# The first value projection fed from input that the host has turned, with the norm's row factor applied behind PSUM

## The chip, the cores and the metric

One core of a Trainium2 chip runs the kernel; the other cores of the chip are idle. The metric is the device time of one execution in microseconds (us), lower is better. A number of the kernel is the median of several executions. Beside them stands one execution with the hardware profiler on, whose own time is given with its span.

## What is computed

A two-layer transformer block is followed by a second block; only the head of the first layer matters here. `x` has 512 rows (tokens) and 1024 columns. The first layer begins with a norm and one wide projection:

```
def rmsnorm(x, g):
    x32 = x.astype(jnp.float32)
    y = x32 * lax.rsqrt(jnp.mean(x32 * x32, axis=-1, keepdims=True) + EPS)
    return y.astype(x.dtype) * g
...
        u = rmsnorm(h, norm_pre[i])
...
    proj = h @ w_in
```

Here `h @ w_in` is `u @ dil_w_in`, with 1024 x 10240 weights: queries, keys and values of three groups of heads, and a gate. The values of the first eight heads are columns 6144 to 6655. Since the norm multiplies row t by one number r(t) and column c by g(c), `u @ w` is the same as `r(t) * ((x * g) @ w)` row by row.

## The kernel before

**Tiling.** Tokens stand in four tiles of 128 rows (`NT` = 4), the 1024 input columns in eight chunks of 128 (`KC` = 8). TensorE multiplies with the contraction along its 128 partitions, so the input of a product must stand turned: `xh` and `xl` are [128, chunk, 512 tokens]. Precision is kept by splitting each operand into a rounded part (hi) and a remainder (lo); each 128x128 by 128x512 block then takes three products, hi*hi, hi*lo, lo*hi (L1132).

**Weights.** They come in pieces of two chunks by 512 columns (512 KB) through four slots of `raw_ring`, issued by SP's queue (L1084). ScalarE rounds a piece into `hi_ring` (L2189), GpSimd subtracts that from the raw piece into `lo_ring` (L2541), and raises the semaphore `lowered`, for which TensorE waits at the first block of the piece. SP issues piece p when piece p - 4 has been lowered. A panel of 512 output columns takes four pieces, in two steps of two pieces; in a step TensorE goes through four PSUM banks b = 0 to 3, 12 products each (`mac(s, b)`), so a panel is 96 products of 512 columns. For a value panel in tile form the turned input is the stationary operand and the weights move; bank b holds the 128 rows of tile b. For a rope panel (queries, keys) the weights are stationary and all 512 tokens move, so it needs the whole input from its first product on.

**Order of work.** The program is a list of jobs written at build time (class `Plan`); each engine walks the whole list in order and does its share of each job. An engine therefore does its parts strictly in the order of the list. `norm_input` (L221) writes the head of the list by hand:

1. `norm_square n` (ScalarE, L2282): sum of squares of tile n; `norm_scale n` (VectorE L1622 the mean, GpSimd L2549 the power -1/2); `norm_make n` (VectorE L2055): x times factor times gain into one of two buffers.
2. `norm_tile n` (TensorE, L1145): eight 128x128 transposes into two banks, 4 and 5 for even n, 6 and 7 for odd n; ScalarE rounds them into `xh` (L2272), and `lower n` (VectorE, L1617) writes `xl` and frees the banks.
3. `round_to k` and `lower_to k`: ScalarE and GpSimd go up to piece k of the weights.

On TensorE this gives: turn 0, turn 1, mac(0,0), turn 2, mac(0,1), turn 3, mac(0,2), mac(0,3), then the four macs of step 1, and then the first rope panel. ScalarE copies each finished bank of the value panel to SBUF (L2199). `settled` makes every engine wait for the large constants.

**Loads at the start.** SP's queue: the identity (64 KB), tile 1 of x, piece 0, tile 3 of x, pieces 1 to 3, the other constants (1.7 MB), the parameters. ScalarE's queue: tile 0 of x, the gain row spread over 128 partitions, tile 2 of x. Tiles of x and the gain row are 128 rows of 4 KB, a piece of weights is 256 rows of 2 KB; each is 512 KB.

Of the kernel before, what the change touches and what calls it, by code (L numbers as in the profile page):

```python
# [9 lines left out]
P = 128  # L10
D = 1024
S = 512
NT = S // P
KC = D // P
KP = 2
PIECE = KP * 512
RAW = 4
# [28 lines left out]
for _name, _n in (("ident", P), ("exchange", P), ("cos", S), ("sin", S), ("mask_first", 384), ("mask_band", 512),  # L46
                  ("mask_causal", 512), ("mask_16", P), ("mask_limit", P), ("onehot", 640)):
    CONSTS[_name] = (_at, _at + _n)
    _at += _n
# [35 lines left out]
VALUE_LEAD, HEAD_RATIO = 3, 2.0  # L85

# [6 lines left out]
class Plan:  # L93
# [41 lines left out]
    def panel(self, kind, w, c0, cols, form, at=(), K=KC, src="x", k_first=0, halves=1, after=(), base=0, late=((),) * 4,  # L135
              wide=(), look=(2, 2, 2), look_at=(0, 0, 0), order=None, needs=None, ready=None, per=2):
        parted = src in ("x", "hidden")
# [83 lines left out]
def norm_input(plan):  # L221

    needs = [(), (), (), ()]
    main = plan.panel("v", "dil_w_in", 6 * D, 512, "tile", at=(0,), look_at=(3, 0), needs=needs)

    def tile(n):
        plan.job("norm_make", n)
        plan.tile_parts("norm_tile", n)

    def lower(n):  # L230
        plan.job("lower", n, 4 + 2 * (n % 2))
        needs[n] = plan.parts[n]

    plan.job("norm_square", 0, None)
    plan.job("norm_scale", 0)
    plan.job("norm_square", 1, None)
    plan.job("round_to", 1)
    tile(0)
    plan.job("norm_scale", 1)
    plan.job("norm_square", 2, None)  # L240
    plan.job("lower_to", 1)
    plan.job("round_to", 2)
    tile(1)
    lower(0)
    plan.job("norm_scale", 2)
    plan.job("norm_square", 3, None)
    plan.job("lower_to", 2)
    next(main)
    tile(2)
    lower(1)  # L250
    plan.job("norm_scale", 3)
    plan.job("round_to", 3)
    next(main)
    tile(3)
    lower(2)
    plan.job("round_to", 4)
    plan.job("lower_to", 4)
    next(main)
    lower(3)
    next(main)  # L260
# [572 lines left out]
def program(nc, I, out):  # L833
    ctx = ExitStack()
    with ctx:  # L835
# [44 lines left out]
        x_landed = [sem(f"x_landed{n}") for n in range(NT)]  # L880
        gain_landed, first_gain_landed, row_landed = sem("gain_landed"), sem("first_gain_landed"), sem("row_landed")
# [120 lines left out]
        sources = {"x": (xh, xl), "hidden": (hidden_hi, hidden_lo), "qm": (qmT,), "qa": (qaT,), "y": (yT,)}  # L1002
# [60 lines left out]

        def sync_program(SP):
            SP.dma_start(consts[:, 0:P], I["consts"][:, 0:P]).then_inc(ident_landed, 16)
            SP.dma_start(x[:, 1, :], I["x"][P:2 * P, :]).then_inc(x_landed[1], 16)
            for p, q in enumerate(pieces):
                if p == 1:
                    SP.dma_start(x[:, 3, :], I["x"][3 * P:4 * P, :]).then_inc(x_landed[3], 16)
                if p == RAW:  # L1070
# [1722 lines left out]
```

## Time and profile before

| quantity | value |
| --- | --- |
| median of 3 runs | 2173.25 us (2172.35 to 2174.26) |
| the profiled execution's own time | 2173.11 us |
| its span | 2171.3 us |
| instructions in the span | 26673 |
| busy share: TensorE, VectorE, ScalarE, GpSimd | 97%, 44%, 40%, 39% |
| first instruction of TensorE's matrix unit | 9.47 us |
| first product of the value panel, first product of the next panel | 14.15 us, 42.42 us |

The span is that of the profiled execution, from its first to its last recorded instruction; its own time includes 1.8 us around it. Times inside the span are counted from its start. In a timeline row the columns are start, duration, engine, line, operation, what is written from what, how many instructions are merged, and in brackets the idle time of that engine before the row and what ended it. SPq and ACTq are the queues that issue transfers.

### The profile page before, as it was taken

To read this page: it belongs to the slowest core of one execution; us is meant where nothing else is said; L and a number is where in the kernel's file an instruction comes from. 1 tells how busy PE (TensorE), PEld (TensorE's weight loads), DVE (VectorE), ACT (ScalarE), POOL (GpSimd) and SP (SyncE) were. 2 spreads that over 40 slices of the span, in tenths; PEclk is the share of its full clock that TensorE was granted. 3 is DMA by queue.
4 is the path that set the end of the run, shared out by engine and by line. 5 is a ranking of instruction groups with operands and counts; after the bars stand their busy time and mean duration, and the time that the engine had idled before them with its cause. 6 is when DMAs were issued, how large, how long until landed. Compare 5 with 4: busy or idle time off the path is not lost. (4 is left out here: it accounts for less than half of the span.)

```text
span 2171.3 us, 26673 instructions
## 1 busy us (share of the span) xinstructions
PE 2098.5 (97%) x10336; PEld 1676.8 (77%) x10336; DVE 952.8 (44%) x1642; ACT 865.3 (40%) x1769; POOL 841.0 (39%) x447
## 2 busy tenths in 40 slices
PE   7999999999999999999999999999999899999998
PEld 6888898877768767679778888787775479888886
DVE  2454535634455575653441711267666532111212
ACT  4654546655454565543331232333332233221321
POOL 4423233323333424353544445344343152444443
PEclk9999999999999999999999999999999899999999
DMA  6322223223452212142443334232344242323331
GB/s 223 87 63 85 78 85 102 76 91 90 163 186 64 88 49 78 50 126 78 122 131 97 97 89 120 70 109 86 109 153 136 78 155 69 98 97 97 97 97 58
DMA packets 130204, 218.67 MB, mean 101 GB/s; under 512 B 8712, under 2 KB 58552, under 8 KB 129872
## 3 DMA queue, kind: packets, MB, share of 16 engines
q1 hardware_dynamic: 111728, 171.78, 26.0%
q0 software_dynamic: 8096, 28.93, 4.1%
q10 hardware_dynamic: 10256, 16.26, 2.2%
q8 instruction: 84, 1.38, 0.3%
q14 instruction: 40, 0.33, 0.1%
HBM read 198.29 MB, written 18.04 MB: 100 GB/s over the span
## 5 line engine op out<-in xcount | busy, mean ns | idle before, releaser
L2541 POOL TENSOR_TENSOR lo_ring<-raw_ring,hi_ring 128x1024 fp32r<-128x1024 f32 (+1 forms) x288 | 695.5, 2437 | 1000.1 <-ACT hi_ring L2189 999.9
L1132 PE MATMUL bank<-xh,hi_ring 128*128 128x512 f32 (+1 forms) x1568 | 608.8, 388 | 1.4 <-POOL lo_ring L2541 0.7
L1132 PE MATMUL bank<-xh,lo_ring 128*128 128x512 f32 (+1 forms) x1568 | 592.4, 378 | 0.0
L1132 PE MATMUL bank<-xl,hi_ring 128*128 128x512 f32 (+1 forms) x1568 | 591.1, 377 | 0.0
L2189 ACT CAST hi_ring<-raw_ring 128x1024 fp32r<-128x1024 f32 (+1 forms) x288 | 288.1, 1045 | 420.4 <-PE bank L1132 396.8
L1132 PEld LDWEIGHTS bank<-xh,hi_ring 128*128 128x128 f32 x1568 | 296.1, 189 | 63.6 <-issue 11.3
L1132 PEld LDWEIGHTS bank<-xh,lo_ring 128*128 128x128 f32 x1568 | 295.4, 188 | 56.0
L1132 PEld LDWEIGHTS bank<-xl,hi_ring 128*128 128x128 f32 x1568 | 296.2, 189 | 52.2 <-issue 1.9
L1132 PE MATMUL bank<-hi_ring,xh 128*128 128x512 f32 (+1 forms) x512 | 208.9, 408 | 5.9 <-POOL lo_ring L2541 2.4
L1132 PE MATMUL bank<-hi_ring,xl 128*128 128x512 f32 (+1 forms) x512 | 201.2, 393 | 0.0
L1132 PE MATMUL bank<-lo_ring,xh 128*128 128x512 f32 (+1 forms) x512 | 200.8, 392 | 0.0
L2203 ACT COPY arena<-bank 32x512 f32<-32x512 f32 x256 | 148.1, 579 | 64.8 <-DVE arena L1555 62.0
L1561 DVE SCALAR_TENSOR_TENSOR arena<-arena,bank 128x512 f32<-128x512 f32 x44 | 30.2, 687 | 252.3 <-ACT arena L2220 252.3
L1132 PEld LDWEIGHTS bank<-hi_ring,xh 128*128 128x128 f32 x512 | 105.0, 205 | 30.2 <-issue 9.5
L1132 PE MATMUL bank<-lo_ring,hidden_hi 128*128 128x512 f32 x320 | 126.9, 396 | 0.0
L1132 PE MATMUL bank<-hi_ring,hidden_hi 128*128 128x512 f32 x320 | 126.9, 396 | 0.0
L1132 PE MATMUL bank<-hi_ring,hidden_lo 128*128 128x512 f32 x320 | 126.8, 396 | 0.0
L1580 DVE SCALAR_TENSOR_TENSOR x<-bank,x 128x512 f32<-128x512 f32 x40 | 27.6, 691 | 225.3 <-PE bank L1132 225.2
L1132 PEld LDWEIGHTS bank<-hi_ring,xl 128*128 128x128 f32 x512 | 104.9, 205 | 17.9
L1132 PEld LDWEIGHTS bank<-lo_ring,xh 128*128 128x128 f32 x512 | 105.4, 206 | 15.6 <-issue 0.2
L2549 POOL TENSOR_TENSOR small<-small,minus_half 128x1 f32<-128x1 f32 (+2 forms) x48 | 40.3, 839 | 145.3 <-DVE small L1622 119.1
L1555 DVE TENSOR_TENSOR arena<-bank,consts 128x512 f32<-128x512 f32 x64 | 44.0, 687 | 91.1 <-PE bank L1132 89.9
(289 smaller groups left out, 2647.6 us busy)
## 6 DMA issues: line engine op xcount, KB each, us to landing
raw_ring<-in_ffn_w_in SPq DMA_DIRECT2D x176, 256.0 KB, 3.2
raw_ring<-in_dil_w_in SPq DMA_DIRECT2D x80, 512.0 KB, 3.6
raw_ring<-in_ffn_w_out SPq DMA_DIRECT2D x44, 512.0 KB, 3.7
raw_ring<-in_diff_w_in SPq DMA_DIRECT2D x32, 512.0 KB, 3.7
raw_ring<-in_w_in SPq DMA_DIRECT2D x32, 512.0 KB, 3.6
arena<-scratch_heads POOLq DMA_DIRECT2D x4, 1584.0 KB, 13.7
scratch_gates<-arena ACTq DMA_DIRECT2D x24, 256.0 KB, 2.0
arena<-scratch_gates POOLq DMA_DIRECT2D x24, 256.0 KB, 5.4
```

Of the source, the lines that this page charges most:

```text
L1132: ins = T.matmul(bank[pb][:, cols if p.form == "feature" else slice(0, p.cols)], lhsT, rhs, start=(k == 0 and m == 0 and half != 1), stop= ...
L1555: V.tensor_tensor(rope_a[:, o % 2, :], psum, const("cos"), ALU.mult).then_inc(cosed, 1)
L1561: V.scalar_tensor_tensor(ff_e[:, o, :], ff_e[:, o, :], 1.0, psum, ALU.add, ALU.mult).then_inc(drained[o], 1)
L1580: V.scalar_tensor_tensor(dst, psum, 0.25 if p.kind == "down" else 0.5, dst, ALU.mult, ALU.add).then_inc(drained[o], 1)
L2189: A.copy(split_home(q)[0][:, 0:q.kq * q.n], raw_ring[:, p % RAW, 0:q.kq * q.n]).then_inc(rounded, 1)
L2203: ins = A.copy(rope_b[32 * quad:32 * quad + 32, o % 2, :], psum[32 * (quad ^ 1):32 * (quad ^ 1) + 32, :])
L2541: G.tensor_tensor(lo, raw_ring[:, p % RAW, 0:q.kq * q.n], hi.bitcast(F32), ALU.subtract).then_inc(lowered, 1)
L2549: G.tensor_tensor(dst, dst, minus_half[:, 0:dst.shape[-1]], ALU.pow).then_inc(made_, 1)
```

## The change

The host hands in x a second time, turned (`x_turned`, 1024 x 512), and puts the gain of the first norm into eight columns beside the identity, where chunk k has its 128 gains in column k. The turned input arrives in four transfers of two chunks (512 KB each, `given_landed`), the first, third and fourth at the head of ScalarE's queue, the second on SP's. ScalarE multiplies each chunk by its gain and rounds it, VectorE computes the same product less the rounded one (`given_pair`). The first value panel takes these as its operands and waits for `given_lowered` chunk by chunk in its first block of each step; it no longer needs the norm. Its banks are multiplied by the row factor when ScalarE copies them out. The first two pieces of weights are lowered by VectorE, the others by GpSimd as before.

The norm of the tiles, their transposes and their splits all stay, since the later panels need them; they are moved behind. TensorE's order becomes mac(0,0), mac(0,1), mac(0,2), turn 0, mac(0,3), turn 1, mac(1,0), turn 2, mac(1,1), turn 3, mac(1,2), mac(1,3), rope. Tile 0 of x, the gain row and tile 2 go behind the three turned transfers on ScalarE's queue; tile 1 stands behind piece 2 and tile 3 behind piece 3 on SP's. The diff, without the declaration of the semaphores, the arrays of the host, and two lines that name the new source:

```
 
 def norm_input(plan):
 
-    needs = [(), (), (), ()]
-    main = plan.panel("v", "dil_w_in", 6 * D, 512, "tile", at=(0,), look_at=(3, 0), needs=needs)
-
-    def tile(n):
-        plan.job("norm_make", n)
+    main = plan.panel("v", "dil_w_in", 6 * D, 512, "tile", at=(0,), src="given", look_at=(3, 0), needs=((),) * NT)
+
+    def split(n):
+        plan.job("round_to", n)
+        plan.job("lower_to", n)
+
+    def square(n):
+        plan.job("norm_square", n, None)
+
+    def turn(n):
         plan.tile_parts("norm_tile", n)
-
-    def lower(n):
         plan.job("lower", n, 4 + 2 * (n % 2))
-        needs[n] = plan.parts[n]
-
-    plan.job("norm_square", 0, None)
+
+    plan.job("given_pair", 0)
+    split(1)
+    plan.job("given_pair", 1)
+    split(2)
+    plan.job("given_pair", 2)
+    plan.job("given_pair", 3)
+    next(main)
+    square(0)
     plan.job("norm_scale", 0)
-    plan.job("norm_square", 1, None)
-    plan.job("round_to", 1)
-    tile(0)
+    split(3)
+    next(main)
+    square(1)
+    plan.job("norm_make", 0)
     plan.job("norm_scale", 1)
-    plan.job("norm_square", 2, None)
-    plan.job("lower_to", 1)
-    plan.job("round_to", 2)
-    tile(1)
-    lower(0)
+    split(4)
+    next(main)
+    turn(0)
+    square(2)
+    plan.job("norm_make", 1)
     plan.job("norm_scale", 2)
-    plan.job("norm_square", 3, None)
-    plan.job("lower_to", 2)
     next(main)
-    tile(2)
-    lower(1)
+    turn(1)
+    square(3)
+    plan.job("norm_make", 2)
     plan.job("norm_scale", 3)
-    plan.job("round_to", 3)
     next(main)
-    tile(3)
-    lower(2)
-    plan.job("round_to", 4)
-    plan.job("lower_to", 4)
+    turn(2)
+    plan.job("norm_make", 3)
     next(main)
-    lower(3)
-    next(main)
+    turn(3)
     plan.job("settled")
     return main
 
...
         w_idx = small[:, 192:208]
         m_max, m_den, s_max, s_den = small[:, 16:24], small[:, 24:40], small[:, 56:60], small[:, 40:56]
         sel_at = [0, P, 3 * P, 6 * P]
-        sources = {"x": (xh, xl), "hidden": (hidden_hi, hidden_lo), "qm": (qmT,), "qa": (qaT,), "y": (yT,)}
+        given = arena[:, after_rope:after_rope + KC * S].rearrange("p (k n) -> p k n", k=KC)
+        given_lo = wide_ring[:, 2:4].rearrange("p a b c -> p (a b c)").rearrange("p (k n) -> p k n", k=KC)
+        sources = {"given": (hidden_hi[:, 0:KC], given_lo), "x": (xh, xl), "hidden": (hidden_hi, hidden_lo), "qm": (qmT,), "qa": (qaT,), "y": (yT,)}
         blocks_of = {0: [[(0, 0)], [(1, 0), (2, 1)], [(3, 1), (4, 2)], [(5, 2), (6, 3)]], 1: [[(i, i)] for i in range(NT)]}
         spans_of = {0: [(0, 128), (128, 256), (384, 256), (640, 256)], 1: [(128 * i, 128) for i in range(NT)]}
 
...
         def ready_value(name_value):
             return made[name_value[0]], name_value[1]
 
+        def give(queue, i):
+            src = I["x_turned"][2 * i * P:(2 * i + 2) * P, :].rearrange("(k p) n -> p k n", p=P)
+            queue.dma_start(given[:, 2 * i:2 * i + 2, :], src).then_inc(given_landed[i], 16)
+
         def sync_program(SP):
-            SP.dma_start(consts[:, 0:P], I["consts"][:, 0:P]).then_inc(ident_landed, 16)
-            SP.dma_start(x[:, 1, :], I["x"][P:2 * P, :]).then_inc(x_landed[1], 16)
+            early = P + KC
+            SP.dma_start(consts[:, 0:early], I["consts"][:, 0:early]).then_inc(ident_landed, 16)
             for p, q in enumerate(pieces):
                 if p == 1:
+                    give(SP, 1)
+                if p == 3:
+                    SP.dma_start(x[:, 1, :], I["x"][P:2 * P, :]).then_inc(x_landed[1], 16)
+                if p == RAW:
                     SP.dma_start(x[:, 3, :], I["x"][3 * P:4 * P, :]).then_inc(x_landed[3], 16)
-                if p == RAW:
-                    SP.dma_start(consts[:, P:], I["consts"][:, P:]).then_inc(consts_landed, 16)
+                    SP.dma_start(consts[:, early:], I["consts"][:, early:]).then_inc(consts_landed, 16)
                     SP.dma_start(params[:, :], I["params"]).then_inc(consts_landed, 16)
                 if p >= RAW:
                     old = pieces[p - RAW]
...
                         rings = [raw_ring[:, q % RAW, 0:piece.kq * piece.n]]
                     rings = [r.rearrange("p (k n) -> p k n", k=piece.kq) for r in rings]
                     for kk in range(piece.kq):
+                        if p.src == "given" and b == 0:
+                            T.wait_ge(given_lowered, k + 1)
                         if p.form == "feature":
                             w = [tile(r[:, kk, :], b) for r in rings]
                             if len(src) == 1:
...
                         consume(panels[steps[a[0]].panel], a[1])
                 elif kind == "rope_end":
                     rope_rest(*pending.pop())
+                elif kind == "given_pair":
+                    for k in (2 * a[0], 2 * a[0] + 1):
+                        hi, lo = [r[:, k, :] for r in sources["given"]]
+                        V.wait_ge(given_rounded, k + 1)
+                        V.scalar_tensor_tensor(lo, given[:, k, :], const("first_gain")[:, k:k + 1], hi.bitcast(F32), ALU.mult, ALU.subtract).then_inc(given_lowered, 1)
+                elif kind == "lower_to" and a[0] <= FIRST_LOWERED:
+                    p = a[0] - 1
+                    q = pieces[p]
+                    V.wait_ge(rounded, q.split + 1)
+                    hi, lo = [r[:, 0:q.kq * q.n] for r in split_home(q)]
+                    V.tensor_tensor(lo, raw_ring[:, p % RAW, 0:q.kq * q.n], hi.bitcast(F32), ALU.subtract).then_inc(lowered, 1)
                 elif kind == "norm_scale":
                     n = a[0]
                     mean_of((norm_rstd[:, 4 + n:5 + n], norm_ss[:, 4 + n:5 + n]), D, squared, job.n + 1, meaned)
...
                 if p.kind == "gate":
                     A.wait_ge(filled[o], p.use[o])
                     A.activation(tile_gate(o, p.at[1]), psum, ACT.Tanh, scale=0.5).then_inc(gate_tanhed, 1)
+                elif p.kind == "v" and p.at[0] == 0:
+                    A.wait_ge(rstd_made, o + 1)
+                    A.wait_ge(filled[o], p.use[o])
+                    A.activation(VV[:, 0, o, :], psum, ACT.Copy, scale=norm_rstd[:, 4 + o:5 + o]).then_inc(drained[o], 1)
                 elif p.kind == "v":
                     A.wait_ge(filled[o], p.use[o])
                     A.copy(VV[:, p.at[0] % 2, o, :], psum).then_inc(drained[o], 1)
...
             for job in jobs:
                 kind, a = job.kind, job.at
                 if kind == "begin":
+                    for i in (0, 2, 3):
+                        give(A, i)
                     A.dma_start(x[:, 0, :], I["x"][0:P, :]).then_inc(x_landed[0], 16)
                     A.dma_start(gain_row[:, :], I["rows"][0, ROWS["pre0"][0]:ROWS["pre0"][1]].partition_broadcast(P)).then_inc(first_gain_landed, 16)
                     A.dma_start(x[:, 2, :], I["x"][2 * P:3 * P, :]).then_inc(x_landed[2], 16)
                     A.wait_ge(halves_set, 1)
                     A.activation(square_tmp[:, 0:36], minus_half[:, :], ACT.Square).then_inc(table_loaded, 1)
                     A.wait_ge(table_loaded, 1)
+                elif kind == "given_pair":
+                    if a[0] == 0:
+                        A.wait_ge(ident_landed, 16)
+                    A.wait_ge(given_landed[a[0]], 16)
+                    for k in (2 * a[0], 2 * a[0] + 1):
+                        A.activation(sources["given"][0][:, k, :], given[:, k, :], ACT.Copy, scale=const("first_gain")[:, k:k + 1]).then_inc(given_rounded, 1)
                 elif kind == "round_to":
                     splits(a[0])
                 elif kind == "settled":
...
                     p = seen.n
                     seen.up()
                     q = pieces[p]
-                    if q.parted:
+                    if q.parted and q.split >= FIRST_LOWERED:
+                        if q.split == FIRST_LOWERED:
+                            G.wait_ge(lowered, FIRST_LOWERED)
                         G.wait_ge(rounded, q.split + 1)
                         hi, lo = [r[:, 0:q.kq * q.n] for r in split_home(q)]
                         G.tensor_tensor(lo, raw_ring[:, p % RAW, 0:q.kq * q.n], hi.bitcast(F32), ALU.subtract).then_inc(lowered, 1)
```

`FIRST_LOWERED` is 2. `chunks(a["norm_pre"][0])` fills the gain columns on the host, and `parted = src in ("x", "hidden", "given")` makes the new source use both parts of the weights.

## Rows read from the trace of the kernel before

**Rows 1.** The page, busy time and share of the span by engine.

```profile
PE 2098.5 (97%) x10336; PEld 1676.8 (77%) x10336; DVE 952.8 (44%) x1642; ACT 865.3 (40%) x1769; POOL 841.0 (39%) x447
```

**Rows 2.** Timeline of TensorE's matrix unit, 0 to 43 us.

```profile
9.47 3.90 PE L1145 MATMUL bank<-consts,arena 128*128 128x128 f32 x16 [9.47 <-DVE arena L2055]
14.15 0.77 PE L1132 MATMUL bank<-hi_ring,xh 128*128 128x512 f32 x1 [0.79 <-POOL lo_ring L2541]
...
18.11 0.79 PE L1132 MATMUL bank<-hi_ring,xh 128*128 128x512 f32 x1 [1.06 <-POOL lo_ring L2541]
...
20.83 1.76 PE L1145 MATMUL bank<-consts,arena 128*128 128x128 f32 x8
22.35 0.47 PE L1132 MATMUL bank<-hi_ring,xh 128*128 128x512 f32 x1
...
25.20 1.03 PE L1145 MATMUL bank<-consts,arena 128*128 128x128 f32 x8
25.99 0.48 PE L1132 MATMUL bank<-hi_ring,xh 128*128 128x512 f32 x1
...
42.42 0.39 PE L1132 MATMUL bank<-xh,hi_ring 128*128 128x512 f32 x1
```

**Rows 3.** Issues on the two hardware queues in the timeline, 0 to 2 us.

```profile
0.75 0.41 ACTq L2383 DMA_DIRECT2D x<-in_x  x1
...
1.67 0.45 ACTq L2385 DMA_DIRECT2D x<-in_x  x1
...
1.18 0.42 SPq L1066 DMA_DIRECT2D x<-in_x  x1
1.66 0.43 SPq L1084 DMA_DIRECT2D raw_ring<-in_dil_w_in  x1
```

**Rows 4.** Transfers of these issues in turn: issuer, count, size, us from issue to landing.

```profile
x<-in_x ACTq DMA_DIRECT2D x1, 512.0 KB, 3.7
...
x<-in_x ACTq DMA_DIRECT2D x1, 512.0 KB, 8.3
...
x<-in_x SPq DMA_DIRECT2D x1, 512.0 KB, 6.4
...
raw_ring<-in_dil_w_in SPq DMA_DIRECT2D x1, 512.0 KB, 8.8
```

**Rows 5.** Queues (q10 ScalarE's, q1 SP's), packets, MB, share: 8-8.5, 9.5-10, 12-13 us.

```profile
q10 hardware_dynamic: 34, 0.14, 67.7%
q1 hardware_dynamic: 32, 0.07, 38.8%
...
q10 hardware_dynamic: 4, 0.00, 0.5%
...
q1 hardware_dynamic: 214, 0.41, 105.0%
```

**Rows 6.** Timeline of VectorE, ScalarE and GpSimd, 8 to 38 us.

```profile
8.04 1.29 DVE L2055 SCALAR_TENSOR_TENSOR arena<-x,small,gain_row 128x1024 f32<-128x1024 f32 x1 [2.13 <-DMA gain_row<-in_rows]
10.52 1.05 ACT L2189 CAST hi_ring<-raw_ring 128x1024 fp32r<-128x1024 f32 x1 [1.70 <-DMA raw_ring<-in_dil_w_in]
...
15.37 1.09 ACT L2282 ACTIVATE arena<-x 128x1024 f32<-128x1024 f32 x1
...
25.83 1.08 ACT L2272 CAST xh<-bank 128x512 fp32r<-128x512 f32 x2 [1.67 <-PE bank L1145]
...
26.45 1.29 DVE L1617 TENSOR_TENSOR xl<-bank,xh 128x512 fp32r<-128x512 f32 x2 [2.51 <-ACT xh L2272]
...
33.01 4.75 POOL L2541 TENSOR_TENSOR lo_ring<-raw_ring,hi_ring 128x1024 fp32r<-128x1024 f32 x2 [2.69 <-ACT hi_ring L2189]
```

**Rows 7.** Groups over the whole span, forms apart: count, busy, mean ns, idle before.

```profile
L2444 ACT ACTIVATE xh<-bank,small 128x512 fp32r<-128x512 f32 x8 | 5.3, 687 | 9.0 <-PE bank L1449 9.0
...
L1771 DVE SCALAR_TENSOR_TENSOR xl<-bank,small,xh 128x512 fp32r<-128x512 f32 x8 | 5.8, 748 | 3.6 <-ACT xh L2444 3.4
L1704 DVE TENSOR_TENSOR arena<-arena 128x1024 f32<-128x1024 f32 x4 | 4.9, 1219 | 0.7 <-issue 0.7
```

More of the change, by code:

```diff
@@ L45 @@
 _at = 0
-for _name, _n in (("ident", P), ("exchange", P), ("cos", S), ("sin", S), ("mask_first", 384), ("mask_band", 512),
+for _name, _n in (("ident", P), ("first_gain", KC), ("exchange", P), ("cos", S), ("sin", S), ("mask_first", 384), ("mask_band", 512),
                   ("mask_causal", 512), ("mask_16", P), ("mask_limit", P), ("onehot", 640)):
@@ L85 @@
 VALUE_LEAD, HEAD_RATIO = 3, 2.0
+FIRST_LOWERED = 2
 Job = namedtuple("Job", "kind at n use")
@@ L136, in panel @@
               wide=(), look=(2, 2, 2), look_at=(0, 0, 0), order=None, needs=None, ready=None, per=2):
-        parted = src in ("x", "hidden")
+        parted = src in ("x", "hidden", "given")
         pi, n = len(self.panels), self.count["panel", kind]
@@ L880, in program @@
         x_landed = [sem(f"x_landed{n}") for n in range(NT)]
+        given_landed, given_rounded, given_lowered = [sem(f"given_landed{n}") for n in range(KC // 2)], sem("given_rounded"), sem("given_lowered")
         gain_landed, first_gain_landed, row_landed = sem("gain_landed"), sem("first_gain_landed"), sem("row_landed")
@@ L2776 @@
                            a["diff_lambda_q1"][0], a["diff_lambda_k1"][0], a["diff_lambda_q2"][0], a["diff_lambda_k2"][0]])[None]
-    given = {"x": a["x"][0], "mem": a["mem_2"][0], "mem_turned": a["mem_2"][0].T, "consts": shape_constants(), "params": params, "rows": rows,
+    consts = shape_constants()
+    lo, hi = CONSTS["first_gain"]
+    consts[:, lo:hi] = chunks(a["norm_pre"][0])
+    given = {"x": a["x"][0], "x_turned": a["x"][0].T, "mem": a["mem_2"][0], "mem_turned": a["mem_2"][0].T, "consts": consts, "params": params, "rows": rows,
              "dil_w_in": a["dil_w_in"][0], "dil_w_out": a["dil_w_out"][0],
```

## The prediction

> **What bounds the kernel now.** I read the page first. TensorE is busy 97% of the span [rows 1], and no other engine comes near. A change that takes no product away can only gain where TensorE stands still or runs at half speed. I then read its timeline from the start, which shows both. Its first instruction comes at 9.47 us, after loading, square, mean, power and scaling of tile 0. The first product comes at 14.15, and a gap of 1.06 stands before the one at 18.11, where the second weight piece was not lowered. From there it runs without a gap, but until 22.35 the matrix unit is at its lower clock: six products take 2.72 us (18.11 to 20.83), eight transposes 1.52 (20.83 to 22.35). Afterwards eight transposes take 0.79 (25.20 to 25.99), and 72 products 16.43 (25.99 to 42.42), 0.228 us each. 512 columns in 0.228 us are close to 2.4 GHz, in some 0.43 us they are 1.2 GHz; I take 0.43 for a product at the lower clock. At 42.42 the next panel begins [rows 2]. So the head is the only place that the change touches. Of the 42.42 us the products and turns at the upper clock need 96 x 0.228 + 4 x 0.79 = 25.1 us. The other 17.4 are start, gaps and half speed; something of those is the prize.
>
> What the change must beat is loading. The issues come 0.4 us apart at the head of each queue [rows 3]. ScalarE's first 512 KB land 3.7 us after issue, at 4.4; SP's second transfer lands at 1.18 + 6.4 = 7.6, its third at 1.66 + 8.8 = 10.5, ScalarE's third at 1.67 + 8.3 = 10.0 [rows 4]. While both queues have work, they advance descriptor by descriptor: 34 against 32 packets in half a microsecond, but 0.14 against 0.07 MB, because x has 4 KB rows and a weight piece 2 KB rows. Both together, or SP's alone, move some 0.41 MB per us [rows 5].
>
> **The change part by part.** *Landing.* The first turned chunks stand where tile 0 of x stood: 4.4 us. Piece 0 is second on SP's queue, where tile 1 landed at 7.6; its neighbour now has equal rows, so I take 7.3. The second turned transfer follows on SP's queue, beside the third and fourth on ScalarE's, all with 2 KB rows: two times 0.52 MB at 0.41 MB per us are 2.6 us, so it lands near 9.9. Piece 1 is fourth. Now ScalarE's queue holds tile 0, gain row and tile 2, with 4 KB rows, and piece 1 gets a third of the bytes: 0.52 / 0.137 = 3.8 us, 13.7. If it shared evenly it would be 9.9 + 2.6 = 12.5. These are the bounds; I take 13.1, in the middle. The tiles of x and the gain row land from 12 to 20 us.
>
> *Splitting.* A chunk of turned input costs ScalarE 0.69 and VectorE 0.75 us, by the same pair of operations elsewhere in this kernel (read from PSUM there, from SBUF here; a tenth either way moves nothing); a weight piece costs VectorE 1.22, by a subtraction of the same shape in SBUF [rows 7], and ScalarE 1.05 [rows 6], where GpSimd takes 2.38 (4.75 for two) [rows 6]. Piece 0: 7.3 + 1.05 + 1.22 = 9.6, and its two chunks of input are ready by then, from 4.4 + 2 x 0.69 + 0.75 = 6.5. So the first products start at about 9.7, not 14.15. They last six times 0.43, to 12.3. Piece 1: 13.1 + 1.05 + 1.22 = 15.4; with the delays of the semaphores I take 15.5. **TensorE stands still from 12.3 to 15.5.** The gap of 1.06 has become 3.2, and the second six products start 2.6 us earlier than their counterpart at 18.11, not 4.4.
>
> *The clock.* Before, the lower clock lasted for 4.2 us of unbroken work after the last gap (18.11 to 22.35) [rows 2]. I take as much from 15.5: to 19.7, which is 10 products. Left are 96 - 16 = 80 products at the upper clock: 80 x 0.228 = 18.2 us, and four turns at 0.79 = 3.2. Without a wait the panel would end at 19.7 + 18.2 + 3.2 = 41.1 us, 1.3 before 42.42. Three of the four turns ran at the lower clock before [rows 2], which is part of what this version gains.
>
> *The turns.* This is where I expect it to be given back. A turn used to find its tile made long before. In the new list `lower n` stands ahead of `norm_make n + 1` on VectorE, so after turn n has started, ScalarE must round and VectorE lower both banks before the next tile is made. From the last turn before: start 25.20, rounding begins 25.83, lowering lasts from 26.45 to 27.74 [rows 2, 6]; VectorE begins its next operation about 0.1 before the end of the last, then `norm_make` takes 1.29 [rows 6]: 28.93 and a delay of 0.05, which is 3.8 us after the turn's start. TensorE has one turn and one mac of 12 products between, 0.79 + 2.74 = 3.5. Stall: 0.3 before turn 1 and 0.3 before turn 2. Before turn 3 it is worse, since ScalarE has in its list between the rounding of tile 1 and that of tile 2 the square of tile 3 (1.15 with its read), two weight pieces of the next panel (2 x 0.95 in a row) and now the copy of bank 0 with its factor (0.55): it begins to round tile 2 at 0.63 + 1.0 + 1.15 + 1.9 + 0.55 = 5.2 us after turn 1 starts, where turn 2, started at 3.8, could be rounded from 4.4. That 0.8 is added to the 0.3: 1.1 before turn 3. Together 1.7 us.
>
> *At no cost:* the eight chunks of turned input on ScalarE and VectorE lie under loading and under the products of step 0 (chunks 4 to 7 are wanted near 29 us). The factor on the way out is in the copy (0.69 for 0.58); only bank 0 counts, above. Its wait for `rstd_made` is for a value some 10 us old; behind it the queue holds only the rounding of tile 2. GpSimd lowers pieces 2 and 3 by 24 us, 5 us ahead of step 1, and loses two pieces of work. Of the queues' tails: constants land about 5 us later (2.1 MB more at 0.41 MB per us), before `settled` needs them, and so do pieces 4 and 5, at 26 to 28 us, when ScalarE can only take them after step 0 at 28. Their lowering then ends near 37.4 against 37.8 before [rows 6]; they are wanted at 42.8. If that cover were gone (a landing after 31 us), each microsecond would first delay tile 2's rounding and so turn 3.
>
> *Sum.* 41.1 + 1.7 = 42.8 against 42.42: the next panel starts 0.4 later. What follows is bound by TensorE and shifts as a whole. The profiled execution took 2173.1, near the median of 2173.25; 2173.1 + 0.4 = **2173.5 us**. This measurement can tell about 0.2%, some 4.3 us, from no change, so I call it the same.
>
> Between the last byte and the landing, the trace shows little: ScalarE's queue still moved four packets after 9.5, and its last transfer landed at 10.0, so under 0.5 us [rows 4, 5]. The Trainium skill (DMA: Bandwidth & Descriptors, Anatomy of one DMA, a fit for transfers issued by GpSimd) puts most of a fixed 2 us there, for the receipt of the write. By that piece 1 would land some 1.5 us later, and the time would be an estimated 2175.0; this trace does not agree, and the case would lie inside the slow rival below.
>
> **The rivals.** *Early landing.* Piece 1 gets through before tile 0 and the gain row take their share. If it lands at 11.0 us, everything from 15.5 on moves by 2.1: 2171.4; if the turns also find their tiles in time, another 1.7: 2169.7. For it: the share of a queue is set only where the other has descriptors ready, and SP's alone moves 0.41 MB per us [rows 5], so any hole between ScalarE's transfers helps piece 1. Against it: six transfers up to piece 1 are 3.1 MB, 7.7 us at 0.41 MB per us; with the first landing at 4.4 after at least 1.3 us of moving, that is 10.8 at the soonest, with nothing moved of tile 0. Only early landing, no stall and a clock that rises a microsecond sooner, all three, would pass 4.3.
>
> *Late landing and a late clock: slower.* Its place is piece 1's landing, and it decides from 12.7 us on, because each microsecond after that is one at the end. If all three 4 KB transfers go first (1.57 MB at 0.41 MB per us from 9.9 on: 13.7) and piece 1 has most of its bytes behind them, it lands near 15.8, which adds 2.7: 2176.2. After 4 to 6 us of standing still between two groups of six products, the clock may also rise later than 4.2 us after; at half speed for three more microseconds it loses 1.5: 2177.7, slower by 0.2%. For it speaks the small share of SP's queue beside 4 KB rows [rows 5]; against it that even a third of the bytes brings piece 1 in by 13.7.
>
> *No stall at the turns.* If only the turn chain is wrong, 2171.8. For it: VectorE's and ScalarE's operations overlap better than single rows show. *The change does nothing for the end*, because the next panel is held by its own pieces at 42 us: 2173. Pieces at 37.4 speak against it.
>
> **How the numbers follow.** My forecast, 2172.4 to 2174.8, has 0.45. Early landing has 0.20, no stall 0.13, late landing or clock 0.17, nothing 0.05. The range reaches from 2170.0 (most of the early case) to 2176.6 (most of the late case) and leaves out less than two in ten. Over 0.2% faster, under 2168.9, needs all gains together: 0.08. Over 0.2% slower needs the whole slow rival: 0.06. Within: 0.86.
>
> **What would show it.** First product at 9.7; a gap of about 3 us in the first mac, ended by VectorE's lowering of piece 1; upper clock from about 19.7; gaps before turns 1, 2 and 3 of 0.3, 0.3 and 1.1, ended by VectorE L2055's counterpart; the first rope product at 42.8. It is wrong if the gap in the first mac is under 1 us or over 5, if TensorE never waits for a made tile, or if gaps appear after the head that were not there.

## The result, and the profile of the changed kernel

| | kernel before | changed kernel |
| --- | --- | --- |
| median of 17 runs each | 2170.86 us (2168.82 to 2174.57) | 2176.22 us (2171.94 to 2186.31) |
| ratio of changed to before | | 1.0026 (95% interval 1.0017 to 1.0034) |
| first profiled execution | 2173.11 us | 2186.31 us |
| first product of the value panel | 14.15 us | 9.45 us |
| first product of the next panel | 42.42 us | 45.80 us |

The change costs 0.26%, about 5.4 us. In the first profiled execution of each the first product of the panel comes 4.7 us sooner, as it should, and the panel still ends 3.4 us later. TensorE's timeline of the changed kernel (start, duration, engine, line, operation, operands, count, idle time before and what ended it) answers to [rows 2]:

```profile
9.45 0.77 PE L1150 MATMUL bank<-hi_ring,hidden_hi 128*128 128x512 f32 x1 [9.45 <-DVE lo_ring L2069]
...
15.32 0.80 PE L1150 MATMUL bank<-hi_ring,hidden_hi 128*128 128x512 f32 x1 [2.97 <-DVE lo_ring L2069]
...
21.42 0.40 PE L1150 MATMUL bank<-hi_ring,wide_ring 128*128 128x512 f32 x1
...
28.96 1.09 PE L1163 MATMUL bank<-consts,arena 128*128 128x128 f32 x8
...
32.81 1.09 PE L1163 MATMUL bank<-consts,arena 128*128 128x128 f32 x8
...
39.26 1.09 PE L1163 MATMUL bank<-consts,arena 128*128 128x128 f32 x8 [2.55 <-DVE arena L2084]
...
45.80 0.40 PE L1150 MATMUL bank<-xh,hi_ring 128*128 128x512 f32 x1
```

Two holes stand there: 2.97 us inside the first block, ended by VectorE's lowering of piece 1, and 2.55 us before the last turn, ended by VectorE's making of tile 3. The second is the one to look into. ScalarE's timeline of the changed kernel has the cast of piece 1, when it has landed:

```profile
12.97 1.04 ACT L2218 CAST hi_ring<-raw_ring 128x1024 fp32r<-128x1024 f32 x1 [2.15 <-DMA raw_ring<-in_dil_w_in]
```
VectorE's timeline has the makings of the four tiles, in order:

```profile
18.73 3.40 DVE L2084 SCALAR_TENSOR_TENSOR arena<-x,small,gain_row 128x1024 f32<-128x1024 f32 x1 [0.74 <-POOL small L2592]
...
27.63 1.28 DVE L2084 SCALAR_TENSOR_TENSOR arena<-x,small,gain_row 128x1024 f32<-128x1024 f32 x1
...
31.48 1.27 DVE L2084 SCALAR_TENSOR_TENSOR arena<-x,small,gain_row 128x1024 f32<-128x1024 f32 x1
...
35.96 3.25 DVE L2084 SCALAR_TENSOR_TENSOR arena<-x,small,gain_row 128x1024 f32<-128x1024 f32 x1
```
GpSimd's has the lowerings that stand beside the first and the last of them:

```profile
18.65 2.39 POOL L2584 TENSOR_TENSOR lo_ring<-raw_ring,hi_ring 128x1024 fp32r<-128x1024 f32 x1
...
33.41 4.71 POOL L2584 TENSOR_TENSOR lo_ring<-raw_ring,hi_ring 128x1024 fp32r<-128x1024 f32 x2
```

The same instruction, the making of a tile, takes 1.28 us twice and 3.40 and 3.25 us twice. Each long one began while GpSimd was lowering a piece: the first 0.08 us after GpSimd's start, and it ended at 22.13, which is 1.09 after GpSimd's end at 21.04; the last began 0.2 us into the second of GpSimd's two lowerings and ended at 39.21, again 1.09 after that lowering ended at 38.12. It looks as if VectorE stood still until GpSimd was through. In this profile of the kernel before all four took 1.28 to 1.29.

The heads are as far apart as the medians, but the first pair of profiles does not show it. Both kernels were profiled three times in all. The product at which the spacing falls from 0.43 to 0.23 us marks the rise from 1.2 to 2.4 GHz:

| execution | holes in the head, us | rise of the clock | next panel starts |
| --- | --- | --- | --- |
| before, 1st | 0.79, 1.06 | 22.35 | 42.42 |
| before, 2nd | 0.77 | 18.3 | 39.85 |
| before, 3rd | 0.67 | 17.5 | 39.51 |
| changed, 1st | 2.97, 2.55 | 21.4 | 45.80 |
| changed, 2nd | 3.06, 2.56 | 21.6 | 45.99 |
| changed, 3rd | 3.05, 2.55 | 18.6, low again 39.0 to 42.4 | 46.14 |

The mean starts are 40.6 and 46.0 us: 5.4 apart, as are the medians of the table above; in a second batch of runs the medians were 3.5 apart, with an interval from 0.9 to 5.9. The profile on which the prediction rests shows the kernel before with a late clock and with a hole of 1.06 us that the other two do not have, 1.8 us above its mean. After the head, the two kernels run alike. The first profiled execution of the changed kernel is 13.2 us longer than that of before, and 9.8 of this lie behind the head, where the granted clock differs. Stages of the same work in both, the kernel before first (stretch, length, busy time and count of the engines, granted clock, DMA share, GB/s):

```profile
42.42:750.00 707.58, 691.65 (x3673) 570.93 (x3672) 344.51 (x534) 375.71 (x877) 249.59 (x128) 1.00 0.32 98
750.00:1000.00 250.00, 235.76 (x1224) 184.32 (x1223) 155.05 (x329) 129.54 (x325) 87.30 (x49) 0.99 0.23 70
...
1500.00:1800.00 300.00, 280.75 (x1269) 193.78 (x1269) 175.05 (x324) 93.68 (x202) 102.96 (x72) 0.97 0.37 118
```
The same stages of the changed kernel, each from the same instruction on:

```profile
45.80:753.40 707.60, 690.27 (x3672) 569.87 (x3671) 344.49 (x533) 375.62 (x877) 249.30 (x128) 1.00 0.31 98
753.40:1007.50 254.10, 239.91 (x1224) 187.32 (x1223) 155.13 (x329) 129.57 (x325) 87.21 (x49) 0.97 0.23 69
...
1507.50:1813.20 305.70, 285.93 (x1269) 199.06 (x1269) 175.44 (x324) 93.68 (x202) 102.70 (x72) 0.95 0.36 116
```

708 us at full clock take the same time to a tenth. Where the granted clock is 0.02 lower, a stage of 250 us takes 4.1 more and one of 300 takes 5.7. In the changed kernel's second profile (2175.72 us) the same two stages, from the same product to the same product, took 248.2 and 300.3 us, and in the third profile of the kernel before 252.8 and 295.1. These falls of the clock come and go between executions of one kernel; they make the spread of the runs, not the difference of the kernels.

### The profile page after: what moved, and what is told of

Read it like the earlier page. It is cut to its first block and busy times, and to the rows that moved or that the text cites. A ratio compares the mean times of both kernels' runs of the same rounds, so it can differ in the third digit from the quotient of the medians.

```text
span 2184.5 us, 26699 instructions
## 1 busy us (share of the span) xinstructions
PE 2106.3 (96%) x10336; PEld 1682.8 (77%) x10336; DVE 966.0 (44%) x1652; ACT 870.1 (40%) x1777; POOL 832.6 (38%) x445
## 5 line engine op out<-in xcount | busy, mean ns | idle before, releaser
L2584 POOL TENSOR_TENSOR lo_ring<-raw_ring,hi_ring 128x1024 fp32r<-128x1024 f32 x286 | 687.5, 2426 | 1006.2 <-ACT hi_ring L2218 1006.1
L1150 PE MATMUL bank<-hi_ring,xh 128*128 128x512 f32 (+1 forms) x480 | 195.3, 407 | 5.4 <-issue 2.2
L1150 PE MATMUL bank<-hi_ring,xl 128*128 128x512 f32 (+1 forms) x480 | 188.2, 392 | 0.0
L1150 PE MATMUL bank<-lo_ring,xh 128*128 128x512 f32 (+1 forms) x480 | 187.9, 391 | 0.0
L1150 PE MATMUL bank<-hi_ring,hidden_hi 128*128 128x512 f32 x352 | 141.8, 403 | 12.4 <-DVE lo_ring L2069 12.4
L1150 PE MATMUL bank<-lo_ring,hidden_hi 128*128 128x512 f32 x352 | 141.1, 401 | 0.0
L1150 PEld LDWEIGHTS bank<-hi_ring,xh 128*128 128x128 f32 x480 | 98.6, 205 | 27.5 <-issue 10.8
L1150 PEld LDWEIGHTS bank<-hi_ring,xl 128*128 128x128 f32 x480 | 98.6, 205 | 16.4
L1150 PEld LDWEIGHTS bank<-lo_ring,xh 128*128 128x128 f32 x480 | 98.9, 206 | 14.4 <-issue 0.2
L2592 POOL TENSOR_TENSOR small<-small,minus_half 128x1 f32<-128x1 f32 (+2 forms) x48 | 40.2, 838 | 156.2 <-DVE small L1640 127.4
L1150 PEld LDWEIGHTS bank<-hi_ring,hidden_hi 128*128 128x128 f32 x352 | 67.2, 191 | 29.1 <-issue 9.4
```

What stands on the lines that cost most here:

```text
L1150: ins = T.matmul(bank[pb][:, cols if p.form == "feature" else slice(0, p.cols)], lhsT, rhs, start=(k == 0 and m == 0 and half != 1), stop= ...
L2584: G.tensor_tensor(lo, raw_ring[:, p % RAW, 0:q.kq * q.n], hi.bitcast(F32), ALU.subtract).then_inc(lowered, 1)
L2592: G.tensor_tensor(dst, dst, minus_half[:, 0:dst.shape[-1]], ALU.pow).then_inc(made_, 1)
```

## The experiments

Two theories stood for the hole before the last turn: VectorE waits for GpSimd's instruction to end, or the order of the lists makes the tile late. The hole in the first block was put down to the landing of piece 1. For each run the text gives the head, which the profile shows to 0.1 us, and the ratio to the kernel before, whose interval is about 0.1% wide to either side, 2 us.

**GpSimd and ScalarE go on to the next panel's pieces one block later.**

```
-    main = plan.panel("v", ..., src="given", look_at=(3, 0), ...)
+    main = plan.panel("v", ..., src="given", look_at=(3, 1), ...)
```

> One value only: ScalarE and GpSimd go on to pieces 4 and 5 at the second block of step 1, not at the first. Theory (VectorE's making of tile 3 took 3.25 us instead of 1.28 because it waited for GpSimd's lowering of piece 5 to end): with GpSimd idle then, it takes 1.28 us, the gap before the last turn falls from 2.55 us to under 0.7 (ScalarE's two casts also leave the way of tile 2's rounding), and the next panel starts near 43.8 us instead of 45.8. Rival (the order of the lists alone makes the gap, VectorE is slow for its own reasons): the making stays above 3 us and the panel starts after 45.

VectorE's timeline in this run, the making of tile 3:

```profile
33.13 1.28 DVE L2084 SCALAR_TENSOR_TENSOR arena<-x,small,gain_row 128x1024 f32<-128x1024 f32 x1
```
And GpSimd's, the lowering of pieces 4 and 5:

```profile
33.41 5.61 POOL L2584 TENSOR_TENSOR lo_ring<-raw_ring,hi_ring 128x1024 fp32r<-128x1024 f32 x2 [2.19 <-ACT hi_ring L2218]
```

The making takes 1.28 us, the hole is gone but for 0.1 us, and the next panel starts at 41.01 instead of 45.80. Median 2172.74, ratio 1.0009 (0.9999 to 1.0018), against 1.0026 and, in the second batch, 1.0016 for the changed kernel; the intervals touch, so that it is the head which shows the gain. Now VectorE came first, by 0.28 us, and GpSimd's two lowerings took 5.61 us instead of 4.71: it is GpSimd that stood still, for 0.9. In every profile here in which the two starts lie more than 0.06 us apart, it is the one that starts second that waits. The theory of VectorE and GpSimd holds. Of the 4.8 us, 2.55 are the hole, 0.8 a piece 1 that landed sooner in this execution (its hole was 2.12), and about 1.5 the clock, which rose at 17.6, 3.0 us after work resumed, instead of 6.1. The last two are not put down to the edit, which leaves the transfers and the first block as they were; why piece 1 landed sooner here is open.

**The makings ahead of the lowering of the tile before.**

```
     split(4)
+    plan.job("norm_make", 1)
     next(main)
-    turn(0)
     square(2)
-    plan.job("norm_make", 1)
     plan.job("norm_scale", 2)
+    turn(0)
     next(main)
...
```

> The makings of tiles 1, 2 and 3 stand ahead of the lowering of the tile before in VectorE's list. Theory (the turns wait since a tile is only made after the last one was turned, rounded and lowered): all three gaps go (0.1, 0.3, 2.55 us in the changed kernel), and the next panel starts near 42.9 us, about 0.5 after the kernel before. Rival (the turns are held by the squares and factors of the tiles, whose rows now land late): a gap of about a microsecond or more stays before some turn.

No turn waits any more. In the list of waits of this run, TensorE's only waits in the head are for lowered pieces (waited for, us in total, times, longest):

```profile
PE bank L1150 <- DVE lo_ring L2069: 12.7, 2, 9.6
```

The squares and factors of tiles 2 and 3 also moved ahead of a turn by this edit. The next panel starts at 41.79, 1.1 earlier than expected, although the hole for piece 1 was 3.12 us and the granted clock was 0.50 from 16.4 to 19.8, after a rise at 15.9. Median 2172.26, ratio 1.0000 (0.9989 to 1.0010). The makings of tiles 0 and 1 still ran into a lowering (3.42 and 3.39 us), at no cost, since TensorE came later. Tile 3 is made at 30.4 here, before GpSimd begins with pieces 4 and 5. So this edit takes away the collision as well as the order and cannot tell them apart; the run before can, since it left the order alone and the order cost nothing there.

**The second turned transfer on ScalarE's queue.**

```
-                if p == 1:
-                    give(SP, 1)
...
-                    for i in (0, 2, 3):
+                    for i in (0, 1, 2, 3):
```

> The second turned transfer moves from SP's queue to ScalarE's, ahead of the third and fourth, so that piece 1 of the weights stands third on SP's queue. Theory (TensorE's 2.97 us gap inside its first block is the landing of piece 1, at 12.9 us): piece 1 lands near 9.9 to 10.5, the gap falls below 0.7, and the next panel starts 2.3 to 2.9 us earlier than in the changed kernel, near 43.1. Rival (rounding and lowering of the turned chunks on ScalarE and VectorE are as late): the gap stays above 1.5 us. Rival on the clock: it rises at about 21 us whatever starts earlier, then only half of the 2.6 us is gained.

Piece 1 lands by 10.0 and the hole in the first block is gone. The head ends at 43.18, 2.6 earlier and as expected, but not by the expected sum: the first product comes 0.8 later, the clock has risen at 14.5 instead of 21.4 (which refutes the rival on the clock), and new holes of 1.42 and 0.25 us open. TensorE's timeline of this run, the turns 0, 1 and 3:

```profile
22.18 1.09 PE L1161 MATMUL bank<-consts,arena 128*128 128x128 f32 x8 [1.42 <-DVE arena L2082]
26.33 1.09 PE L1161 MATMUL bank<-consts,arena 128*128 128x128 f32 x8 [0.25 <-DVE arena L2082]
...
36.63 1.09 PE L1161 MATMUL bank<-consts,arena 128*128 128x128 f32 x8 [2.55 <-DVE arena L2082]
```

TensorE is now early at the first turn, whose tile was made from 18.70 on and took 3.42 us, again behind a lowering of GpSimd's that began at 18.64. That collision was there in the changed kernel too (18.73, 3.40 us) and cost nothing, because TensorE was late itself. The making of tile 1 shows the wait by another length: it began at 24.69, 0.5 us before the end of a lowering, and took 1.58 us, again ending 1.09 after that end. Median 2174.20, ratio 1.0011 (0.9999 to 1.0022).

**Both edits.** The makings ahead and the transfer moved.

> The two edits of the runs before together. If they are independent, the next panel starts near 40.2 us, 2.2 before the kernel before and 5.6 before the changed one, and the median is about 2 us under that of the kernel before. Rival (the squares of the tiles now hold the turns, since the tiles of x land at 12 to 20 us): it starts after 41.5.

The next panel starts at 40.95, later than the 40.2 expected, and no gain of 2 us shows in the median; the rival, a start after 41.5, did not come either. The first making again takes 3.43 us and the second 3.40, each behind a lowering of GpSimd's; the first turn waits 1.99 us. Behind this hole the clock falls (stretch, length, busy, granted clock, DMA share, GB/s):

```profile
12.90:19.50 6.60, 6.60 (x30) 1.00 1.05 423
...
23.00:26.40 3.40, 3.40 (x9) 0.50 0.97 368
```

The engine was busy in both stretches; in the second it made 9 products in 3.40 us where it had made 30 in 6.60, and the row gives half clock, by an estimate from these two rows about 1.7 us lost. Median 2171.03, ratio 1.0000 (0.9989 to 1.0012).

**VectorE lowers all four pieces of the first panel.** On top of both edits:

```
-FIRST_LOWERED = 2
+FIRST_LOWERED = 4
```

> The kernel with both edits (makings ahead, second turned transfer on ScalarE's queue), and VectorE lowers all four pieces of the first panel instead of two. Theory (a making of 3.4 us is one that waits for GpSimd's 2.4 us lowering that began just before it): with GpSimd idle, all four makings take 1.28 us, the gap of 1.99 us before the first turn falls to under 0.5, and the next panel starts near 39 us, against 40.95 with both edits alone. Rival (the first making is slow for another reason, or the gain row that lands at 18.3 us holds it anyway): the gap stays above 1.5 us.

VectorE's timeline of this run:

```profile
19.27 1.28 DVE L2082 SCALAR_TENSOR_TENSOR arena<-x,small,gain_row 128x1024 f32<-128x1024 f32 x1
20.53 1.21 DVE L2067 TENSOR_TENSOR lo_ring<-raw_ring,hi_ring 128x1024 fp32r<-128x1024 f32 x1
22.19 1.28 DVE L2082 SCALAR_TENSOR_TENSOR arena<-x,small,gain_row 128x1024 f32<-128x1024 f32 x1 [0.45 <-POOL small L2590]
```
TensorE's, the first turn and the start of the next panel:

```profile
20.60 1.09 PE L1161 MATMUL bank<-consts,arena 128*128 128x128 f32 x8 [0.35 <-DVE arena L2082]
...
38.20 0.40 PE L1148 MATMUL bank<-xh,hi_ring 128*128 128x512 f32 x1
```

With GpSimd out of the way each of the four makings takes 1.27 or 1.28 us, although VectorE has 2.4 us of work more, and the first turn waits 0.35. Of the 2.75 us gained on the run before, 1.6 are this hole, and most of the rest is the fall of the clock, which did not come here. The next panel starts at 38.20, the earliest of the comparable heads, 2.4 before the mean of the kernel before and 7.8 before the changed one. Median 2168.56 against 2170.48 for the kernel before in this batch. The ratio, 0.9998 (0.9986 to 1.0010), does not tell the two apart.

**Transposes of the identity while TensorE waits for data.** On top of that:

```
                 if kind == "begin":
                     T.wait_ge(ident_landed, 16)
+                    for _ in range(32):
+                        T.transpose(tile(bank[7], 0), ident, ident)
```

> As the run before, and TensorE makes 32 transposes of the identity into an unused bank while it waits for the first data, from 3.6 us on. Theory (half speed after the start costs the head 1.5 to 6 us, depending on when the clock rises, and work before the first product lets it rise earlier): products run at the upper clock from the first or nearly so, and the next panel starts 1 to 3 us earlier, at 36 to 38. Rival (the rise comes at a time of its own, whatever the engine did): the same start as in the run before, give or take its spread.

The products run at the upper clock from the first, and nothing is gained. TensorE's timeline of this run:

```profile
9.92 0.50 PE L1148 MATMUL bank<-hi_ring,hidden_hi 128*128 128x512 f32 x1 [0.78 <-DVE lo_ring L2069]
12.38 0.50 PE L1148 MATMUL bank<-hi_ring,hidden_hi 128*128 128x512 f32 x1 [0.80 <-DVE lo_ring L2069]
20.72 1.09 PE L1161 MATMUL bank<-consts,arena 128*128 128x128 f32 x8 [1.04 <-DVE arena L2084]
```

A faster engine comes to each piece sooner and waits for it: 0.78, 0.80 and 1.04 us. The first turn starts at 20.72, where it started at 20.60 in the run before, and the next panel at 38.33. The data set the pace here, not the clock. Median 2168.55, ratio 0.9992 (0.9980 to 1.0004). The expectation of 1 to 3 us was wrong. The rival named the right start for a wrong reason, since the clock did rise earlier after work of TensorE.

**The same transposes in the kernel before.**

> The kernel before, with only the 32 transposes of the identity ahead. If half speed costs it what the other theory says (it ran at half speed until 22.35 us), the next panel starts 2 to 4 us earlier than 42.42, near 39; and then the change with all mends has less than 3 us over it. Rival: no difference, 42.4.

Next panel at 42.07; there are holes of 0.92 us before the second turn, 1.52 before the first product and 2.33 before the second piece (GpSimd's lowering of piece 1 took 3.44 us, as in the first profile of the kernel before), and the clock was at half again from 18.3 to 21.7. Median 2172.36, ratio 1.0018 (1.0005 to 1.0031). The rival holds: no gain, if anything a loss.

**VectorE lowers the first two pieces in the kernel before.** This is one part of the change alone, by the same lines as in its diff.

> The kernel before, with only one part of the change: VectorE lowers the first two pieces. Theory: the gaps of 0.79 and 1.06 us before the first and the second piece shrink to nothing, since 1.22 us stand for 2.36 and 3.46; the next panel starts about 1.5 us earlier, near 41. Rival (VectorE is then late with the makings and lowerings of the tiles): no gain.

Next panel at 40.83, within the spread of the kernel before (39.5 to 42.4). The lowering of piece 0 now stands ahead of the making of tile 1 on VectorE, and the second turn waits 3.04 us for it; what the pieces gain, the turns give back. Median 2169.45, ratio 1.0001 (0.9991 to 1.0010). The rival holds.

**Both kernels again.** Unchanged, for their heads in further profiles.

> The changed kernel once more, to see its head in a second profile. Theory (the gaps of the head belong to the kernel, the time at which the clock rises does not): first product at 9.4 to 9.6 us, a gap of 2 to 3.5 us inside the first block and one of 2 to 3 us before the last turn again; the rise of the clock anywhere from 13 to 22 us, and with it the next panel from 42.5 to 46. The median is 3 to 6 us above that of the kernel before.

> The kernel before once more. Theory: the same gaps of 0.79 and 1.06 us, but the clock's rise, at 22.35 us in the first profile, comes earlier in others; then the next panel starts between 39 and 42.4 us, and the distance between the kernels is larger than the 3.4 us of the first pair of profiles. Rival: 42.4 again, and the rest of the difference of the medians lies behind the head.

> The kernel before a third time, with the same theories: gaps of 0.79 and 1.06 us as ever, the next panel from 39 to 42.4 us as the clock has it.

> The changed kernel a third time, with the same theories: the gaps stay, the next panel starts from 42.5 to 46 us as the clock has it.

They gave the table of the section above. The changed kernel's median in this batch was 2175.53, ratio 1.0016 (1.0004 to 1.0027). Its holes agree to 0.1 us in all three profiles; the rise of the clock does not. In the kernel before, the hole of 1.06 us before the second piece is no fixed part of it either. The making of tile 2 on VectorE and GpSimd's lowering of piece 1 begin side by side there. In the first profile:

```profile
14.55 1.28 DVE L2055 SCALAR_TENSOR_TENSOR arena<-x,small,gain_row 128x1024 f32<-128x1024 f32 x1 [0.78 <-POOL small L2549]
...
14.60 3.46 POOL L2541 TENSOR_TENSOR lo_ring<-raw_ring,hi_ring 128x1024 fp32r<-128x1024 f32 x1
```
And in the second:

```profile
14.50 3.51 DVE L2055 SCALAR_TENSOR_TENSOR arena<-x,small,gain_row 128x1024 f32<-128x1024 f32 x1 [0.78 <-POOL small L2549]
...
14.55 2.39 POOL L2541 TENSOR_TENSOR lo_ring<-raw_ring,hi_ring 128x1024 fp32r<-128x1024 f32 x1
```

VectorE leads by 0.05 us both times, and once GpSimd is held and once VectorE; the third profile is like the second (14.46, 3.52 us). When the two begin within 0.05 us of each other, their recorded starts do not tell who waits. It matters for TensorE: a held lowering delays piece 1 and opens the hole of 1.06 us, a held making of tile 2 opens none.

The third execution of the changed kernel shows that the long hole can have a price of its own (stretch, length, busy, granted clock, DMA share, GB/s):

```profile
39.00:42.40 3.40, 3.40 (x11) 0.51 0.75 255
42.50:46.00 3.50, 3.50 (x17) 1.00 0.01 6
```

From 0.9 us behind the hole of 2.55 us TensorE ran at 1.2 GHz for 3.4 us, with 11 instructions in that time where the next 3.5 us have 17. The first two profiles do not have it.

## Why the prediction was right and where it was wrong

The measured median lies in the range, 2.7 us above the central value, and that is in part luck. The sum and the range rest on 2173.1 us for the kernel before, near its median of three runs; the median of 17 was 2170.86. As a difference, the forecast was 0.4 us longer, within 3.1 shorter and 3.5 longer; measured were 5.4, outside of it, and 3.5 in the second batch, at its edge. The call "the same" was too sure: the loss is 0.26%, with 0.2% still inside its interval, and slower had been given 0.06.

*First product, step Splitting:* 9.7 expected, 9.45 to 9.60 measured. *Piece 1, step Landing:* 13.1 expected, cast from 12.97 on; the hole was 3.0 for 3.2. The bounds of 12.5 and 13.7, from the sharing of the two queues, held here; the tenth of a microsecond is luck, since 13.1 was their middle, and in the run that moved only GpSimd's work piece 1 came 0.8 sooner. A landing 1.5 us later than 13.1, as the Trainium skill's 2 us behind the last byte would have it (DMA: Bandwidth & Descriptors, Anatomy of one DMA, a fit for transfers issued by GpSimd), did not come.

*The clock:* 4.2 us of half speed after the hole were expected, by one execution of the kernel before. Measured were 6.1, 6.0 and 3.1, in the kernel before 4.2, 1.3 and 0.6 after the start of the second piece. A single profile gave a number to something that varies by several microseconds. This step should have had bounds from 0 to 6 us, and the reference head a band of its own: 42.42 was 1.8 above the mean of three.

*The turns:* the step that failed. The order of the list was priced at 0.3, 0.3 and 1.1 us. The first two holes were too small to be listed (turns 1 and 2, at 28.96 and 32.81, start 0.1 us after the product before them would have let them), and the third was 2.55. The chain of waits was read rightly: turn 1 starts 3.79 us after turn 0, for 3.8 expected, and the rounding of tile 2 begins 5.2 us after turn 1 starts, as expected. What was wrong is the duration of `norm_make` beside a GpSimd lowering. It was taken at 1.29 us from a row where GpSimd was idle, and it took 3.25. With 1.28 for it the third hole would have been 0.6 us, by an estimate from the rows above; the other 2.0 are the wait for GpSimd. The run that moved GpSimd's work showed that wait by itself.

The trace of before held the clue, in a row that the prediction did not use: GpSimd's 3.46 us, shown above, for a lowering that takes 2.38. The Trainium skill (SBUF — State Buffer, Who interferes with whom) has the rule: VectorE and GpSimd share a pair of ports as an exclusive lock, a VectorE instruction with two SBUF inputs contends for it with a GpSimd instruction that reads SBUF, and the one that comes second blocks. The making reads `x` and `gain_row`, both in SBUF; the lowering of a tile into `xl` has one of its two inputs in PSUM, and was never over 0.70 us for 512 columns, beside a lowering of GpSimd's or not. The heads of all runs agree: each making that was held ended 1.08 or 1.09 us after GpSimd's end. That the ports are the cause is the skill's; the runs show which pairs of instructions wait, and for how long.

*At no cost:* right for the chunks and the pieces of the next panel. One term was missing. All kernels with the new operands space their products at the upper clock by 0.234 us until 1 to 2 us into the next panel, wherever that starts (38 to 46 us), where the kernel before has 0.227 from 28 us on; against the 0.228 of the prediction that is 0.5 us over 76 products. No run separates a cause.

*Sum:* 42.8 expected, 45.8 measured. The last turn was held 1.6 us longer than expected (2.7 us, counted from when the next instruction could have started; the hole of 2.55 is counted from the modelled end of the last product). The other terms are: the two turns before it 0.4 less, the later clock 1.0 more, the earlier piece 1 0.2 less, the spacing 0.5 more, and the turns themselves 0.5 more (three took 0.85 us for 0.79, and the first product behind each is followed after 0.32). *The range* reached this far for the sake of the slow rival. Of its two parts the late landing did not happen and the late clock did; the rest was paid by a wait that no rival named.

## What to carry to other kernels

When work is moved on one engine, look at what the engine beside it is doing at the new time, not only at who waits for whom: on VectorE and GpSimd an instruction with two SBUF inputs can take 3.4 us instead of 1.3, and a row of before with an odd duration can show it. Getting the first product 4.7 us earlier was worth nothing, since the panel's end is set by the last input of each link (piece 1, then each turned tile); of the profiled heads only those with all three mends (makings ahead, transfer moved, four pieces on VectorE) end ahead of all the old ones, and even there the time of the whole kernel cannot be told from before. And a head of a kernel deserves three profiles: that of the kernel before moved by 2.9 us between them, 1.1 by who waited for whom and most of the rest by the rise of the clock.

## What was not expected of the hardware

- A lowering on GpSimd that started 0.08 us ahead of a making held VectorE until it had ended: 3.40 us for 1.28. The other way round, a making that began 0.28 us ahead lengthened GpSimd's pair of lowerings from 4.71 to 5.61 us. With 0.05 us between the starts it went either way.
- The clock's rise in the head came anywhere from 12.9 to 22.4 us in the kernels without early transposes, and four times it was at half again, for 3.4 us each, within 1.2 us after a hole of 2.0 to 3.1 us (from 16.4, 18.3, 23.0 and 39.0 us in four different runs). Other holes of that length, the same one in the same kernel among them, had no such effect.
- Products whose operands lie in the new places are 0.007 us further apart at the same granted clock (0.234 for 0.227), and so are the first few of the panel behind them. This is open.
